# A 31-tap depthwise convolution: moved from two engines to VectorE alone

### What is the reference?

```python
def project(h, w_in, q_g, k_g):
    p = h @ w_in
    q, k, v, u, g = jnp.split(p, SPLITS, axis=-1)
    ...
    q = head_rms(q, N_HEADS, q_g)
    ...

def depthwise_conv(x, w, b):          # 31 taps, 512 channels here
    C = x.shape[-1]
    y = lax.conv_general_dilated(x, w[:, None, :], window_strides=(1,), padding='SAME',
                                 dimension_numbers=('NWC', 'WIO', 'NWC'), feature_group_count=C)
    return y + b

def conformer_conv(u, dw_w, dw_b, ln_g, ln_b, w_conv_out):
    a, b = jnp.split(u, 2, axis=-1)
    h = a * jax.nn.sigmoid(b)
    h = depthwise_conv(h, dw_w, dw_b)
    h = jax.nn.silu(layer_norm(h, ln_g, ln_b))
    return h @ w_conv_out
```

### What does the change do?

GpSimd's loop of taps is removed, with its scratch tile and ScalarE's wait for it. VectorE makes all 124 taps. It makes 28 of them, of the first tile, in the query loop, four in each of the steps 1 to 7; the other 96 keep the counts of `TAPS_AT`. The first tap of a tile adds the bias.

```diff
-DVE_TAPS = 24
-POOL_TAPS = TAPS - DVE_TAPS
+Q2_TAPS = 28
...
-        for f in range(CONV_T):
-            gp.wait_ge(bank_free, BASE["glu"] + 2 * (f + 1) + 2)
-            for n, tap in enumerate(range(DVE_TAPS, TAPS)):
-                x, w = u_pad[:, f, tap:tap + T], vcol("dw_w", f * TAPS + tap)
-                if n == 0:
-                    gp.tensor_scalar(conv[:, f, :], x, w, vcol("dw_b", f), ALU.mult, ALU.add).then_inc(sem("pool_tap"), 1)
-                else:
-                    gp.wait_ge(sem("pool_tap"), f * POOL_TAPS + n)
-                    gp.tensor_scalar(conv_p[:], x, w, None, ALU.mult).then_inc(sem("pool_product"), 1)
-                    gp.wait_ge(sem("pool_product"), f * (POOL_TAPS - 1) + n)
-                    gp.tensor_tensor(conv[:, f, :], conv[:, f, :], conv_p[:], ALU.add).then_inc(sem("pool_tap"), 1)
...
-            if g == 14:
-                act.wait_ge(sem("pool_tap"), CONV_T * POOL_TAPS)
...
+        def conv_taps(first, count):
+
+            for at in range(first, first + count):
+                f, tap = divmod(at, TAPS)
+                x, w = u_pad[:, f, tap:tap + T], vcol("dw_w", f * TAPS + tap)
+                if tap == 0:
+                    dve.wait_ge(bank_free, BASE["glu"] + 2 * (f + 1) + 2)
+                    dve.tensor_scalar(conv[:, f, :], x, w, vcol("dw_b", f), ALU.mult, ALU.add).then_inc(sem("conv_step"), 1)
+                else:
+                    dve.wait_ge(sem("conv_step"), at)
+                    dve.scalar_tensor_tensor(conv[:, f, :], x, w, conv[:, f, :], ALU.mult, ALU.add).then_inc(sem("conv_step"), 1)
+
+        def taps_at(w, n):
+
+            conv_taps(Q2_TAPS + sum(c for at, c in TAPS_AT.items() if at < (w, n)), TAPS_AT.get((w, n), 0))
+
         for m in range(H2 + 2):
             if m < H2:
                 panel_lo(BASE["q2"] + m + AHEAD)
+            if 1 <= m <= H2:
+                conv_taps(4 * (m - 1), min(4, Q2_TAPS - 4 * (m - 1)))
             if m >= 2:
                 q2_low(m - 2)
             if 1 <= m <= H2:
                 q2_tail(m - 1)
```

More of the change, by code:

```diff
@@ L239, in build @@
     conv = place("conv", [P, CONV_T, T], F32, pool + 20600)
-    conv_p = place("conv_p", [P, T], F32, pool + 17408)
     glu_s = place("glu_s", [P, 2, T], F32, pool + 4096)
@@ L442, in build @@
     GATE2_OUT.update({15: 14, 17: 15})
-    assert sum(TAPS_AT.values()) == CONV_T * DVE_TAPS
+    assert sum(TAPS_AT.values()) + Q2_TAPS == CONV_T * TAPS
     block = ctx.enter_context(nc.Block())
@@ L1854, in o2_lo @@
             dve.tensor_tensor(q2_lo[:, h, :], o_n[:], q2_hi[:, h, :].bitcast(F32), ALU.subtract).then_inc(sem("o2_done"), 1)
[L1856 to L1869, removed]
         def ln_sums():
-            dve.wait_ge(sem("conv_step"), CONV_T * DVE_TAPS)
+            dve.wait_ge(sem("conv_step"), CONV_T * TAPS)
             dve.wait_ge(sem("o_normed"), H2)
```

### What does the profiler show before the change?

The page is one execution under the profiler, slowest core; times in us unless marked ns, Lnnn a source line. Parts: engine busy times, 40 slices in busy tenths (PEclk is TensorE's granted clock), DMA queues, the critical chain, the costliest instruction groups (busy, mean ns, idle before and its releaser), DMA issues.

```text
span 1675.5 us, 22066 instructions
## 1 busy us (share of the span) xinstructions
PE 1625.4 (97%) x7994; PEld 1344.2 (80%) x7994; DVE 1110.6 (66%) x1701; ACT 716.6 (43%) x1237; POOL 165.0 (10%) x188
## 2 busy tenths in 40 slices
PE   9999989989999999999999999999999999999997
PEld 7887777767888888888877787888779888888886
DVE  7666787776676666763687479998765744444446
ACT  5436866655443231322443234445633432232233
POOL 0121200000310000000003970000000000000000
PEclk9999999999999999999999999999999999999999
DMA  5566411111626555532213221121332332332333
GB/s 166 174 170 190 118 39 50 51 58 64 248 91 210 181 199 183 198 133 65 99 55 134 79 73 48 61 63 52 111 109 89 88 96 92 101 100 89 99 100 101
DMA packets 50289, 185.45 MB, mean 111 GB/s; under 512 B 7112, under 2 KB 9416, under 8 KB 47776
## 3 DMA queue, kind: packets, MB, share of 16 engines
q1 hardware_dynamic: 39888, 136.76, 25.6%
q0 software_dynamic: 10320, 47.62, 8.9%
HBM read 174.85 MB, written 6.87 MB: 108 GB/s over the span
## 4 chain that ended last, share of the span: by engine, by line
PE 82%; DVE 11%; ACT 4%; issue 3%; DMA 1%; SPq 0%; ACTq 0%; DVEq 0%
PE ps L2064 18%; PE ps L2066 18%; PE ps L2065 18%; PE ps L2128 2%; PE ps L2130 2%; PE ps L2129 2%; PE ps L2314 2%; PE ps L2316 1%; PE ps L2275 1%; PE ps L2315 1%; PE ps L2480 1%; PE ps L2479 1%; PE ps L2481 1%; DVE w_lo L1210 1%; PE ps L2300 1%
## 5 line engine op out<-in xcount | busy, mean ns | idle before, releaser
L2064 PE MATMUL ps<-h_hi,w_hi 128*128 128x512 f32 x832 | 329.0, 395 | 5.7 <-DVE h_lo L1722 1.9
L2066 PE MATMUL ps<-h_hi,w_lo 128*128 128x512 f32 x832 | 324.0, 389 | 0.0
L2065 PE MATMUL ps<-h_lo,w_hi 128*128 128x512 f32 x832 | 323.9, 389 | 0.0
L1210 DVE TENSOR_TENSOR w_lo<-raw,w_hi 128x1024 fp32r<-128x1024 f32 x180 | 226.8, 1262 | 100.2 <-ACT w_hi L687 79.3
L620 ACT ACTIVATE w_hi<-raw 128x1024 fp32r<-128x1024 f32 x125 | 131.3, 1051 | 166.4 <-DMA raw<-in_panels 166.4
L2064 PEld LDWEIGHTS ps<-h_hi,w_hi 128*128 128x128 f32 x832 | 156.2, 188 | 45.2 <-DVE h_lo L1722 4.4
L2065 PEld LDWEIGHTS ps<-h_lo,w_hi 128*128 128x128 f32 x832 | 156.3, 188 | 33.6 <-issue 1.9
L2066 PEld LDWEIGHTS ps<-h_hi,w_lo 128*128 128x128 f32 x832 | 156.2, 188 | 32.8
L2064 PE MATMUL ps<-f_hi,w_hi 128*128 128x512 f32 x408 | 164.7, 404 | 0.0
L2065 PE MATMUL ps<-f_lo,w_hi 128*128 128x512 f32 x408 | 159.1, 390 | 0.0
L2066 PE MATMUL ps<-f_hi,w_lo 128*128 128x512 f32 x408 | 159.0, 390 | 0.0
(11 more groups left out here) (432 smaller groups left out, 3346.5 us busy)
## 6 DMA issues: line engine op xcount, KB each, us to landing
raw<-in_panels SPq DMA_DIRECT2D x251, 512.0 KB, 3.5
wm<-in_w_mod POOLq DMA_DIRECT2D x16, 1536.0 KB, 8.1
scratch_r<-scratch_t POOLq DMA_DIRECT2D x8, 320.0 KB, 5.1
kd<-k_hi POOLq DMA_DIRECT2D x16, 128.0 KB, 2.5
kd<-k_lo POOLq DMA_DIRECT2D x16, 128.0 KB, 3.2
bias<-scratch_c POOLq DMA_DIRECT2D x8, 256.0 KB, 4.1
bias<-scratch_r POOLq DMA_DIRECT2D x8, 256.0 KB, 3.0
X<-in_x POOLq DMA_DIRECT2D x1, 2048.0 KB, 8.3
```

The source lines that it names most:

```text
L1210: dve.tensor_tensor(w_lo[:, n % RING], raw[:, n % RING], w_hi[:, n % RING].bitcast(F32), ALU.subtract)\
L2064: pe.matmul(out, w_hi[:, u, b, :], hi[:, k, :N], start=start, stop=False)
L2065: pe.matmul(out, w_hi[:, u, b, :], lo[:, k, :N], start=False, stop=False)
L2066: ins = pe.matmul(out, w_lo[:, u, b, :], hi[:, k, :N], start=False, stop=stop)
```

### How long did it take before?

| what | value |
|---|---|
| time, median of 3 runs (lowest, highest) | 1673.06 us (1672.94, 1674.73) |
| the profiled execution's own time, its span | 1677.28 us, 1675.5 us |
| TensorE, VectorE, ScalarE, GpSimd busy | 97%, 66%, 43%, 10% of the span |
| chain that ended last | TensorE 82%, VectorE 11%, ScalarE 4%, issue 3% |
| taps on GpSimd: first start, last start | 906.1 us, 994.6 us |
| taps on VectorE: number, median, first and last start | 96, 747 ns, 999.6 us, 1180.2 us |
| starts of TensorE's sums for queries 1 to 5 | 954.35, 961.59, 968.83, 976.07, 983.30 us |
| 1020 to 1060 us: TensorE, VectorE busy | 40.00 us, 34.87 us |

### Faster or slower?

Run time stayed within half a per cent, up by 0.37%.

The change makes the kernel slower: 1681.16 us median of ten runs against 1673.89 us for the kernel before, ratio 1.0037 with a 95% interval of 1.0027 to 1.0048. The ratio, which leaves out one disturbed run of 1806.12 us that the median contains, is worth 6.2 us (0.0037 x 1673.89; interval 4.5 to 8.0 us).

What follows compares the result with a forecast made beforehand. The VectorE-ScalarE ring beside a full TensorE bounds the query stage: 8.5 us steps put the last split 5.4 us late; 3.1 us of taps less 2.0 of stretch make about 6.4, unrecovered: 1679.4 us, range 1676.4 to 1682.4.

Steps and rivals of the forecast that it cites:

- ring: Block two's query stage: VectorE and ScalarE wait for each other each step; slower than TensorE's 7.24 us per query falls behind.
- What bounds the stage: Block two's query stage: TensorE is kept full at 7.24 us per query, but the VectorE-ScalarE ring decides when attention starts.
- The step: Query loop: 6.91 us less 0.41 and 1.09 of GpSimd's stretch, plus 3.1 for four taps, becomes 8.5 us.
- The lag: End of query loop: last split 5.4 us late, last query remainder about 6.4 us late, and attention's start follows.
- The credit for GpSimd's silence: Query loop: without GpSimd's 28 taps, a split falls from 1.63 to 1.22 us, a query remainder from 1.78 to 0.69.
- The delay isn't recovered.: Attention: the 96 remaining taps keep their slots and TensorE is full, so the 6.4 us lag lasts.
- The time: Whole kernel: 1679.4 us, range 1676.4 to 1682.4; slower given chance 0.83.
- The way named for the other outcome: Attention regains the lag, VectorE idle 13% of 1020 to 1060 us: about 1673.5 us; faster 0.04, within 0.2% 0.13.

### Why was the prediction right?

The main cause: in each query step VectorE and ScalarE form a ring, in which VectorE waits for ScalarE's rounding and ScalarE for VectorE's product. That ring had 1.74 us of room per step against TensorE, measured with the taps left out. Four taps of 3.0 us were put into it, so that the ring, at 8.43 us a step, fell behind TensorE's 7.24 us a query, and attention started 6 us late. It is shown on the chip from three sides. With the 28 taps left out the kernel took 0.9985 of the time before; with two taps a step, which still fit the room, also 0.9985; with all 28 taps in the same steps but behind the query's own operations, where VectorE would otherwise wait for ScalarE, 1.0006. The change itself took 1.0037.

Point by point:

- What bounds the stage. The prediction said that TensorE is full there, and that a ring slower than 7.24 us per query falls behind unseen until attention. Right: TensorE shows no wait for weights in the loop, and the lag comes out at its end, as new waits of 1.47 and 3.77 us for ScalarE's copies.
- The step. Predicted: the 6.91 us of a step before, less 0.41 and 1.09 us of GpSimd's stretch, plus 3.1 us for four taps, 8.5 us in all. Measured: 8.43 us, as four taps took 3.02.
- The lag. Predicted 5.4 us at the last weight split and 6.4 us at the last query remainder; measured 5.0 and 6.0 us, counted from VectorE's last product of the gated input in each trace. The missing 0.4 us are the step's 0.08, five times.
- The credit for GpSimd's silence. The prediction took the long rows of VectorE (1.63 for 1.22 us, 1.78 for 0.69 us) as stretched by GpSimd. Right: in one run with GpSimd made busy again beside the change, steps rose to between 10.7 and 12.1 us while it worked, were 8.42 us once it was quiet, and the kernel took 1692.28 us. With no taps added, the end of GpSimd's taps gives only 2.5 us, since the steps of before took 7.34 us on average ((989.20 - 952.51) / 5), 0.1 us more than TensorE's query.
- "The delay isn't recovered." The prediction let the lag last to the end, since TensorE is full in attention. Right against the kernel with the taps left out, though the two traces of before and after alone hide it. From the last product of the gated input to the end of the trace, that kernel takes 737.2 us, the one with two taps a step 737.5, the one with the taps behind the query's operations 739.9, the change 744.8. Against the first of these the other three are 0.0, 2.2 and 7.1 us late at the last query remainder, and 0.3, 2.7 and 7.6 us at the end: nothing comes back. The kernel before is 1.1 us late there but 3.1 us at the end (740.2), and against it the change's 6.0 us shrink to 4.5.
- What these 1.5 us are. The prediction left out both parts. About 0.3 us: one of VectorE's five taps between the last remainder and attention's row maxima now adds the bias and takes 0.54 us instead of 0.75 (4.09 us from the last remainder's start to the end of the five, 4.42 before). The other 1.2 us go with TensorE's clock. In the kernel before, the granted clock was 0.94 and 0.72 between 1010 and 1020 us, and VectorE then waited 0.74 us for a rounded tile that comes from TensorE's transposes. After the change it was 0.66 between 1005 and 1010 us, where TensorE was filling in gate products; TensorE took the first probabilities 0.7 us after ScalarE had made them (1011.77 against 1011.09 us), but its next wait, for a weight remainder, was 0.66 us instead of 1.23. In the other three kernels the clock was 1.00 throughout from 936 to 1640 us. One execution of each kernel was traced, so how often the kernel before loses this 1.2 us is open.
- The time. Predicted 1679.4 us, 6.4 us over before; measured 1681.16 us, and 6.2 us by the ratio, with an interval of 4.5 to 8.0. That 6.2 comes so close to 6.4 is in part luck, as the times differ by more than that with TensorE's clock. The kernel before took 1672.6 to 1674.1 us in runs with a mean granted clock of 0.997, and 1679.4 to 1679.9 us at 0.990. The mean was 0.993 over nine runs of the change and 0.995 over 29 of the kernel before. Where both have runs of the same mean clock (0.996, 0.995, 0.994, 0.992, 0.990), the change is 3.8 to 5.2 us slower. This may be low, since the fall at 1005 us after the change lowers the mean too, and cost little where it stood. Whether the change itself lowers the clock is open.

The way named for the other outcome, that attention regains the lag in VectorE's idle time, fell: TensorE is busy for 40.00 of the 40 us from 1020 to 1060 us before and 39.86 after.

### What carries over to other kernels?

In a loop where in-order engines wait for each other in turn, add up one turn of the ring, waits included, and compare it with the engine that paces the loop: the difference is all the room that new work on the ring has (here 1.74 us of 7.24), and what exceeds it is paid at every turn, though the pacing engine looks full throughout. Put extra work behind the operation that releases the partner, not ahead of it; then it fills the wait for the partner's answer. An engine's total busy time says neither how much room there is nor where.

### What did the runs show of the hardware?

GpSimd's stretch has a pattern. Beside GpSimd's operations, many of VectorE's with both tensors in SBUF grew: a split from 1.22 to as much as 2.25 us, a remainder from 0.69 to 1.78, and four taps from 3.11 to 5.19 with GpSimd made busy again beside the change. Not each did: a remainder at 954.69 us in the kernel before took 0.68 us beside a product of GpSimd's that took 2.94. The rotation's product, with one operand in PSUM, stayed at 0.68 to 0.69 us throughout. GpSimd lost too: its product of a tap took 1.57 us at best and up to 2.94 us beside VectorE in the kernel before. The Trainium skill ("SBUF — State Buffer", section "Who interferes with whom") says that a VectorE instruction with two SBUF inputs contends with a GpSimd instruction that reads SBUF, and that one with at most one does not, outside VectorE's 2-port performance modes. The traces agree on both.

TensorE's granted clock fell for a few microseconds near the start of attention in the traces of the kernel before and of the change, and not in those with the taps left out, with two a step, or with the taps behind the query's operations. Where it falls bears on what it costs: 1.2 us went with it in the kernel before; after the change the first probabilities were taken 0.7 us late, and a wait that was 0.6 us shorter gave most of that back. Columns are those of the view by stretches (microseconds; busy time and count of each engine; the granted clock third from last, then DMA share and GB/s). The kernel before:

```profile
1005.00:1010.00 5.00, 4.07 (x23) 3.21 (x23) 4.79 (x8) 3.94 (x8) 0.00 (x0) 1.00 0.31 91
1010.00:1015.00 5.00, 3.47 (x19) 2.51 (x18) 4.96 (x7) 0.53 (x2) 0.00 (x0) 0.94 0.04 14
1015.00:1020.00 5.00, 5.00 (x23) 4.14 (x22) 4.38 (x9) 3.44 (x6) 0.38 (x1) 0.72 0.02 3
```

After the change:

```profile
1005.00:1010.00 5.00, 5.00 (x17) 3.94 (x16) 4.83 (x10) 1.72 (x3) 0.00 (x0) 0.66 0.00 0
1010.00:1015.00 5.00, 4.91 (x29) 3.92 (x27) 4.82 (x7) 3.55 (x8) 0.00 (x0) 1.00 0.35 93
1015.00:1020.00 5.00, 4.13 (x24) 3.34 (x25) 4.93 (x9) 0.46 (x1) 0.00 (x0) 1.00 0.05 16
```

Matmuls of that stretch in TensorE's timeline after the change:

```profile
1006.90 0.63 PE L2468 MATMUL ps<-h_lo,w_hi 128*128 128x512 f32 x1
1007.33 0.63 PE L2469 MATMUL ps<-h_hi,w_lo 128*128 128x512 f32 x1
...
1009.24 0.40 PE L2468 MATMUL ps<-h_lo,w_hi 128*128 128x512 f32 x1
1009.47 0.40 PE L2469 MATMUL ps<-h_hi,w_lo 128*128 128x512 f32 x1
```

They start 0.43 us apart at the lower of the two levels (1.2 GHz) and 0.23 us apart at the upper (2.4 GHz). Ahead of the fall TensorE had waited 0.93 and 1.23 us in the kernel before, and 3.77 us after the change. With the taps moved behind the query's operations it had waited 0.66, 0.84 and 1.23 us, and the clock stayed at 1.00 all through this stretch; so the waits alone don't tell whether it falls.
